# Query scale moved forward, expert-gate products spread, merge gates ahead of attention's end, unread products at the norms

## The edit

Four things. The attention scale is multiplied into the queries (into the rope table for the 8 heads, into the copy of the queries for the windowed heads), and the maximum is negated by the reduction itself, so that no scale step follows it. The 8-column expert-gate products are put between the extra gather's blocks, in another bank, and VectorE's use of them moves behind the blocks' splits. The merge's gate products no longer wait for attention's outputs, and the first two halves of their weights are split inside layer 1's attention loop and earlier at layer 0's end. At the norms after the first, two products that nothing reads precede the spread product, and three more the latent products.

```diff
-            s["gsl"], s["row"] = results(1, [7]), results(1, [6])
+            s["gsl"], s["row"] = results(1, [3]), results(1, [6])
...
-                    nc.scalar.copy(naq[:, i, 0:nq], bank[b][:, 0:nq]).then_inc(free[b], 1)
+                    nc.scalar.activation(naq[:, i, 0:nq], bank[b][:, 0:nq], ACT.Identity, scale=NA_SCALE).then_inc(free[b], 1)
...
                         nc.scalar.activation(prob[:, i % 2, qb, 0:nk * P], bank[b][:, 0:nk * P], ACT.Exp,
-                                             bias=smx[:, i % 2, 2 + qb:3 + qb], scale=scale,
+                                             bias=smx[:, i % 2, 2 + qb:3 + qb], scale=1.0,
...
                     if i + 2 < len(its):
                         softmax(i + 2)
+                    if l == 1 and i in (3, 5):
+                        half_high(2 * s0 + 16 + i // 5)
                     if (l, i) in group_at:
                         mod_rows(group_at[l, i])
+                if l == 0:
+                    half_high(2 * s0 + 16)
+                out_high(len(its) - 1)
+                if l == 0:
+                    half_high(2 * s0 + 17)
                 preload(ACT.Sigmoid)
-                half_high(2 * s0 + 16)
-                out_high(len(its) - 1)
-                half_high(2 * s0 + 17)
                 high(s0 + 9)
...
                         if kind == "na" and q0 == 0:
                             dve.wait_ge(nab_in[l], 16)
-                            link(nc.vector.scalar_tensor_tensor(out=bank[b][:, 0:S_LAT], in0=nab[:, h, qb, :], scalar=1.0 / NA_SCALE,
-                                                                in1=bank[b][:, 0:S_LAT], op0=ALU.mult, op1=ALU.add))
-                        link(nc.vector.tensor_reduce(smx[:, i % 2, qb:qb + 1], bank[b][:, 0:nk * P], AX, ALU.max))
-                        nc.vector.tensor_scalar(smx[:, i % 2, 2 + qb:3 + qb], smx[:, i % 2, qb:qb + 1], -scale, None,
-                                                ALU.mult).then_inc(max_done, 1)
+                            link(nc.vector.tensor_tensor(bank[b][:, 0:S_LAT], bank[b][:, 0:S_LAT], nab[:, h, qb, :], ALU.add))
+                        nc.vector.tensor_reduce(smx[:, i % 2, 2 + qb:3 + qb], bank[b][:, 0:nk * P], AX, ALU.max, negate=True)\
+                          .then_inc(max_done, 1)
...
                         out_low(i - 1)
-                low(s0 + 8)
+                    if l == 1 and i in (4, 6):
+                        half_low(2 * s0 + 16 + i // 5)
+                if l == 0:
+                    half_low(2 * s0 + 16)
                 out_low(len(its) - 1)
+                if l == 0:
+                    half_low(2 * s0 + 17)
                 low(s0 + 9)
...
                     if i == 1:
                         for kb in range(KB):
+                            if kb == n_unit:
+                                unit_gates()
+                                hidden(0)
                             b, was = L["gx"][kb]
                             dve.wait_ge(gxhi_done, KB * l + kb + 1)
                             unshifted(hx_lo, hx_hi, kb, b, n_ext * P).then_inc(free[b], 1)
...
-                    if i == 0:
-                        unit_gates()
-                    hidden(i)
+                    if i > 0:
+                        hidden(i)
...
+            def unread(b, n):
+
+                for _ in range(n):
+                    nc.tensor.matmul(bank[b][:, 0:256], ident[:], x[:, 0, 0:256], start=True, stop=True)
+
             def norm_spread(res, n, nt):
 
                 claim(res[1])
+                if n > 0:
+                    unread(res[1][0], 2)
                 pe.wait_ge(spread_done, n + 1)
...
                 for res in L["qlat"] + L["kvlat"]:
                     claim(res)
+                if l > 0:
+                    unread(L["qlat"][0][0], 3)
...
                 pe.wait_ge(ada_mod, ada_upto[l])
-                for b, was in L["fto"] + L["O"]:
-                    pe.wait_ge(free[b], was + 1)
                 s = s0 + N_IN + N_UP
                 for j in range(N_MERGE):
                     M = L["merge"][j]
                     for a in range(3):
                         feature_major(s, M["gate"][2 * a:2 * a + 2], nq)
                         s += 1
+                    for b, was in L["fto"] + L["O"]:
+                        pe.wait_ge(free[b], was + 1)
...
-                        b, was = L["gsl"][0]
-                        claim((b, was))
+                        if ns == 2:
+                            slot_rows(1, 512, n_unit * P)
+                        bg, wasg = L["gsl"][0]
+                        claim((bg, wasg))
                         pe.wait_ge(g4_done, l + 1)
                         pe.wait_ge(permx_done, l + 1)
-                        for u_ in range(n_unit):
-                            for t in range(nt):
-                                ins = nc.tensor.matmul(bank[b][:, 8 * u_:8 * u_ + 8], perm[:, t, u_ * P:(u_ + 1) * P],
-                                                       g48[:, t, :], start=(t == 0), stop=(t == nt - 1))
-                        ins.then_inc(full[b], 1)
-                        if ns == 2:
-                            slot_rows(1, 512, n_unit * P)
-                        else:
-                            pe.wait_ge(permx_done, l + 1)
                         for kb in range(KB):
                             claim(L["gx"][kb])
                             gather(L["gx"][kb], htok_hi, kb, 512, n_unit * P, True)
                             gather(L["gx"][kb], htok_lo, kb, 512, n_unit * P, False)
                             shifted(L["gx"][kb], kb, 512, n_unit * P)
+                            if kb < n_unit:
+                                for t in range(nt):
+                                    ins = nc.tensor.matmul(bank[bg][:, 8 * kb:8 * kb + 8], perm[:, t, kb * P:(kb + 1) * P],
+                                                           g48[:, t, :], start=(t == 0), stop=(t == nt - 1))
+                            if kb == n_unit - 1:
+                                ins.then_inc(full[bg], 1)
...
-    by_head = np.concatenate([np.ones((NOPE, T)), cos, sin], 0)
+    by_head = np.concatenate([np.ones((NOPE, T)), cos, sin], 0) * MLA_SCALE
```

More of the change, by code:

```diff
@@ L737, in softmax @@
                     kind, h, q0, k0, nk = its[i]
-                    scale = MLA_SCALE if kind == "mla" else NA_SCALE
                     for qb in range(2):
```

## The program it belongs to

```python
h   = rmsnorm(x, norm1_g) * (1 + sc1) + sh1          # sc, sh, g: from c @ w_ada
o_a = softmax(q @ k.T * MLA_SCALE) @ v               # 8 heads; q = rope(rmsnorm(q_lat) @ w_q_up)
o_b = softmax(q @ k.T * NA_SCALE + bias) @ v         # 4 heads, windowed plus context keys
o_c = fft2(u).real
g_a, g_b, g_c = split(sigmoid(h @ w_gate + b_gate))
y   = (g_a * (o_a @ w_br_mla) + g_b * (o_b @ w_br_na) + g_c * (o_c @ w_br_ft)) @ w_out
x   = x + g1 * y
h   = rmsnorm(x, norm2_g) * (1 + sc2) + sh2
x   = x + g2 * grouped_moe(h)                        # 16 experts in 4 groups, top 2 of one group
...
return rmsnorm(x_lat, final_norm_g)
```

## Baseline

| | |
|---|---|
| time, median of 3 runs | 1297.76 us (1297.61 to 1303.72) |
| profiled execution | 1297.62 us, span 1295.9 us |
| TensorE (PE) busy | 1230.4 us, 95% |
| weight loads (PEld) busy | 977.0 us, 75% |
| VectorE (DVE) busy | 868.3 us, 67% |
| ScalarE (ACT) busy | 695.1 us, 54% |
| mean granted TensorE clock | 0.978 |
| low half of a weight half chunk, L922 on DVE | x400, mean 1233 ns |
| high half of the same, L545 on ACT | x400, mean 1051 ns |
| second of the three products, tokens stationary, L1557 on PE | x512, mean 347 ns |
| row maximum of a score block, L1166 on DVE | x72, mean 598 ns |
| exponential of a score block, L744 on ACT | x72, mean 617 ns |

### Profiler output for the unedited kernel

The page is one execution under the profiler, slowest core; times in us unless marked ns, Lnnn a source line. Parts: engine busy times, 40 slices in busy tenths (PEclk is TensorE's granted clock), DMA queues, the critical chain, the costliest instruction groups (busy, mean ns, idle before and its releaser), DMA issues.

```text
span 1295.9 us, 17781 instructions
## 1 busy us (share of the span) xinstructions
PE 1230.4 (95%) x6748; PEld 977.0 (75%) x6748; DVE 868.3 (67%) x1410; ACT 695.1 (54%) x1043; POOL 14.9 (1%) x28
## 2 busy tenths in 40 slices
PE   6999999899999999999999998899789998999997
PEld 4777555588888886888888887786489996888875
DVE  5644656333443647499998996757656567899986
ACT  4433554423333334488886784435545545788863
POOL 1100000000000000000000000000000000000000
PEclk9999999999999999999999999899899999999998
DMA  9621899622222210399998993331035532799981
GB/s 362 264 98 65 324 391 383 235 98 98 98 98 98 98 65 10 123 366 369 369 367 312 335 368 130 114 128 65 1 103 190 188 137 98 283 369 369 369 302 61
DMA packets 38563, 268.98 MB, mean 208 GB/s; under 512 B 4240, under 2 KB 5392, under 8 KB 6480
## 3 DMA queue, kind: packets, MB, share of 16 engines
q1 hardware_dynamic: 37520, 263.39, 54.6%
q0 software_dynamic: 960, 4.46, 0.9%
HBM read 266.78 MB, written 1.05 MB: 207 GB/s over the span
## 4 chain that ended last, share of the span: by engine, by line
PE 85%; DVE 8%; ACT 3%; DMA 2%; issue 1%; SPq 0%; DVEq 0%; ACTq 0%; PEldq 0%
PE bank L1556 22%; PE bank L1558 22%; PE bank L1557 22%; PE bank L2021 3%; PE bank L1636 3%; PE bank L1857 2%; DVE lo L922 2%; DMA raw<-weights 2%; PE bank L1839 2%; PE bank L1814 2%; DVE smx L1166 1%; PE bank L2116 1%; PE bank L1908 1%; PE bank L2117 1%; PE bank L1749 1%
## 5 line engine op out<-in xcount | busy, mean ns | idle before, releaser
L922 DVE TENSOR_TENSOR lo<-raw,w_hi 128x1024 fp32r<-128x1024 f32 x400 | 486.8, 1233 | 221.0 <-ACT w_hi L545 216.7
L545 ACT CAST w_hi<-raw 128x1024 fp32r<-128x1024 f32 x400 | 418.1, 1051 | 274.5 <-PE bank L1558 268.3
L1556 PE MATMUL bank<-h_hi,w_hi 128*128 128x512 f32 (+1 forms) x512 | 179.3, 350 | 12.6 <-DVE o_sp L1184 8.0
L1557 PE MATMUL bank<-h_lo,w_hi 128*128 128x512 f32 (+1 forms) x512 | 177.7, 347 | 0.0
L1558 PE MATMUL bank<-h_hi,lo 128*128 128x512 f32 (+1 forms) x512 | 177.6, 347 | 0.0
L1556 PE MATMUL bank<-w_hi,h_hi 128*128 128x512 f32 (+1 forms) x320 | 126.6, 396 | 0.3 <-DVE h_lo L1408 0.2
L1558 PE MATMUL bank<-w_hi,h_lo 128*128 128x512 f32 (+1 forms) x320 | 124.2, 388 | 0.0
L1557 PE MATMUL bank<-lo,h_hi 128*128 128x512 f32 (+1 forms) x320 | 124.1, 388 | 0.0
L1556 PEld LDWEIGHTS bank<-h_hi,w_hi 128*128 128x128 f32 x512 | 99.0, 193 | 30.6 <-issue 17.5
L1558 PEld LDWEIGHTS bank<-h_hi,lo 128*128 128x128 f32 x512 | 98.8, 193 | 11.7
L1557 PEld LDWEIGHTS bank<-h_lo,w_hi 128*128 128x128 f32 x512 | 98.9, 193 | 11.2
(11 more groups left out here) (261 smaller groups left out, 1991.9 us busy)
## 6 DMA issues: line engine op xcount, KB each, us to landing
raw<-weights SPq DMA_DIRECT2D x248, 1024.0 KB, 5.0
x<-tokens SPq DMA_DIRECT2D x4, 512.0 KB, 6.6
nab<-na_bias POOLq DMA_DIRECT2D x2, 1024.0 KB, 9.2
rp<-rope POOLq DMA_DIRECT2D x2, 512.0 KB, 4.2
ft<-dft POOLq DMA_DIRECT2D x2, 512.0 KB, 5.3
out<-x SPq DMA_DIRECT2D x4, 256.0 KB, 2.5
fd<-dft POOLq DMA_DIRECT2D x2, 128.0 KB, 5.9
vec<-vectors SPq DMA_DIRECT2D x1, 176.0 KB, 2.2
```

The lines of the kernel that those rows point to most:

```text
L545: nc.scalar.copy(w_hi[:, g % N_HI, :], raw[:, ring_slot[c], o:o + HALF]).then_inc(hi_done, 1)
L922: nc.vector.tensor_tensor(lo[:, ring_slot[c], o:o + HALF], raw[:, ring_slot[c], o:o + HALF], w_hi[:, g % N_HI, :].bitcast(F32), ALU.subtra ...
L1556: nc.tensor.matmul(o, l_hi, r_hi, start=start, stop=False)
L1557: nc.tensor.matmul(o, l_hi, r_lo, start=False, stop=False)
```

## Expected

The prediction took TensorE (95% busy) to bound the kernel. Its terms, 3.4 + 3.5 + 2 + 2 + 1 + 1.5 + 2 = 15.4 us, were cut to 14 us for hand-overs, giving 1283.8 us, range 1277 to 1291.

## Timing with the edit

Run time went down by 1.4%.

The changed kernel takes 1283.33 us (median of 4 runs, 1281.95 to 1283.88), against 1300.07 us for the kernel before over all its runs beside it; the ratio estimated from the runs is 0.9864, 95% interval 0.9838 to 0.9889 (the two medians alone give 0.987). The two profiled executions, 1297.62 and 1283.59 us, differ by 14.0 us; the rest of the 16.7 us between the medians is scatter of the kernel before, whose profiled execution was one of its fastest.

What follows compares the result with a forecast made beforehand.

Steps and rivals of the forecast that it cites:

- the two ends of attention: Gate products' wait for the last attention split dropped, first weight halves converted earlier: 3.4 us in layer 0, 3.5 in layer 1.
- 2 us of clock: Gates behind attention in both layers: they begin slowly after the gap, and a shorter gap should return about 2 us.
- The score blocks: Attention blocks without the 0.15 us scale step: about 2 us left in layer 1, 1 us in layer 0.
- the two weight halves: Layer 1's attention loop: two halves of 1.23 us enter it, leaving about 2 of the 4.5 us offered.
- Layer 0's loop: Layer 0's score blocks lie mostly under TensorE work and weight loads, so 1 us was counted.
- The norms: Unread products fill waits of 1.39 and 3.10 us before spread and latent products: 2 us, last norm included.
- The expert-gate products: 28 products taking 3.47 us, spread between wide gathers: some loading hides, the following slow gathers speed up, 1.5 us.
- The feared wait for the first hidden block: Both layers: later expert-gate work makes TensorE wait; with layer 1's stretched VectorE loop, all gains return, at 1299 us.
- hand-overs: Whole kernel: some of the 15.4 us sum will be lost in these, so 14 us was forecast.

## Looking back

### Why the prediction was right

**Main cause.** The change made the kernel 16.7 us faster (1300.07 to 1283.33 us), and the largest part comes from the two ends of attention, where TensorE used to stand idle before the merge's gates. With the merge part (the dropped wait and the early split of the first two weight halves) undone in the changed kernel it takes 1295.0 us, 11.6 us more; with the merge part alone the kernel before comes down to 1293.0, 7.5 us less. In the traces the gap before the gates shrank from 4.5 to 1.2 us in layer 0 and from 3.5 to nothing in layer 1, and the gates behind it were 1.4 us shorter in each layer because they ran at the upper clock: 9.7 us together. The 6.9 us of gap and the 1.4 us in layer 1 show in every trace that has both edits. The 1.4 us in layer 0 do not: in three other kernels with both edits the clock fell there all the same, and layer 0's gates took 34.4 to 35.3 us, against 34.2 before and 32.8 in the changed kernel.

**The size of the ends was right, the reason only half.** The prediction said that the gates wait 4.54 and 3.50 us for the last attention split, and counted 3.4 + 3.5 us for dropping that wait, with 2 us of clock; the traces show 3.3, 3.6 and 2.8. (It read the clock from a product of 0.63 us against a mean of 0.35 that mixes products of 256 and 512 columns; one of 512 takes 0.39 us at the upper clock.) But the wait was long because VectorE split two weight halves (2.44 us) before the 0.42 us split on which TensorE waited. With the wait alone put back, the kernel took 1286.1 us and the gates waited only 1.8 and 1.3 us; with the late halves alone put back, 1287.6 us; with both, 1295.0. Either edit alone would have removed most of the gap, and neither can be priced by itself.

**The score blocks were mis-sized in two terms that partly cancelled.** The prediction offered 4.5 us for the missing scale step in layer 1 and took back 2.5 for the two weight halves that enter the same VectorE loop. The halves cost nothing that shows: without them the loop took 52.6 and 52.7 us in two kernels, with them 52.7, and with the scale step 55.9 either way. The loop gained 3.3 us between the two traces. Of that, 1.2 us fell in the first eight items, at the full clock in both kernels: 0.4 us ahead of the first value products, 0.2 in each of the next two pairs of items, where value products followed each other at 7.72 us before and follow at 7.51 now, and 0.4 in the last pair. It is only 0.2 us a pair in the middle because there TensorE takes over as the limit. The chain of waits of the changed kernel over one such pair (start us, us, what):

```profile
896.27 1.95 PE bank L1872 x16
898.22 1.02 PE bank L1854 x8
899.24 1.72 PE bank L1829 x4
900.96 0.87 PE bank L1854 x8
901.83 1.72 PE bank L1829 x4
903.55 0.22 issue
903.77 1.95 PE bank L1872 x16
```

Nothing but TensorE is left on it, so a further cut on VectorE would be worth nothing in these items. The rest, 2.0 us, came in the windowed items, where the clock was low for 6.8 us before and for 3.4 us after (0.94 to 0.97 over the loop). With the missing clock share taken off the loops of four kernels, about 1.4 us remain for the step, an estimate. Layer 0's loop gained the 1.0 us that was forecast: it took 113.2 to 113.6 us in the three kernels with the step, 112.1 to 112.7 in the five without. With the scale step put back the kernel took 1289.5 us, 6.1 more; its profiled execution was the slowest of four (1293.8 us), and its loop also had a lower clock (0.89).

**The norms came out near the forecast, by a route that held only once.** Counted were 2 us. At layer 1's norm the spread product took 1.13 us instead of 2.04, the latents began at a granted 1.00 instead of 0.63, and the stretch took 77.4 us instead of 80.7. In the five kernels with the unread products it took 77.4 to 79.4 us, in the three without them 80.7 to 80.9. They did not keep the clock up each time: in three of the five it still fell in this stretch, for 3.4 to 6.8 us, against 10.2 us in the three without. At the last norm nothing was gained: the clock had already fallen before the norm's sums, and the stretch took 11.3 us against 10.1 before and 10.8 without the products. Taking them all out cost 2.0 us, though the intervals of the two kernels overlap.

**The expert-gate products gave less than the 1.5 us counted, and gave it by the clock.** From the row product ahead of them (`diag` by `ones`) to the end of layer 0's extra gather it was 21.9 us before and is 21.2 now (518.68 to 540.6, 514.69 to 535.9). In the kernel before the clock fell 2.9 us into the block of 8-column products and stayed low for 3.4 us. In the kernel with the merge part alone, which has the block too, it fell 3.5 us from the block's start, just behind its end, and the stretch took 21.9 us; in the six kernels with the products spread it did not fall, and all of them took 21.2. So of the two reasons given, hidden loading and faster gathers behind the products, the second shows. Against it stands a new wait. The 3.47 us of the block used to cover ScalarE's copy of that row; without it TensorE waits for the copy, 0.57 us in layer 0 and 1.5 us in layer 1, where the same stretch took 10.2 us before and after. Layer 0's wait:

```profile
517.01 0.95 PE L2036 MATMUL bank<-perm,htok_hi 128*128 128x384 f32 x4 [0.57 <-ACT sbr L882]
```

No run changed this part alone, so its share of the time is read from the traces only. The feared wait for the first hidden block did not come: no wait of TensorE on it shows in the changed kernel.

**What was given back.** The forecast deducted 1.4 us for hand-overs. The traces show other losses: 1.2 us ahead of layer 0's first score (granted clock 0.99 before, 0.97 after), 2.3 us at layer 0's second norm, 0.9 between the merge of layer 1 and the last norm, and 1.2 at the last norm. The second of them has the same products in the same order. In the kernel before, the clock fell 4.8 us into its narrow products and stayed low for 3.4 us; in the changed kernel it fell 2.2 us into them and stayed low for 10.2 us. The Trainium skill, "TensorE: Matmul & The Clock Gate", section "What's actually happening", says that the gate's rhythm runs free of the kernel's start, so that the same code meets a change of clock at different places; the trace agrees, with 4.8 and 2.2 us for the same products. The loss follows no part of the change. Two kernels with the merge part and without the unread products took 13.6 us (the changed kernel without these products) and 15.8 us (the kernel before with the merge part alone); two with the unread products took 13.8 us (the wait alone put back) and 15.3 us (the merge part undone). A rebuild can gain or lose the same 2 us.

**Luck in the sum.** The forecast of 1283.8 us lies 0.5 us from the measured 1283.33, closer than its terms were. Between the traces the ends of attention gave 9.7 us for 8.9 counted, the score blocks 4.3 for 3, the norms 2.1 for 2 and the expert-gate products 0.7 in layer 0 for 1.5 in all; the clock alone moved single stretches by up to 2.3 us either way. And the forecast took 14 us off the first median of the kernel before, 1297.76 us, where the median of all its runs is 1300.07 and the gain 16.7.

### What to carry to other kernels

When a tensor engine waits at the end of a stage, look at what stands ahead of the releasing instruction in its own engine's queue: the split it waited for took 0.42 us, and 2.44 us of other work stood before it. Move that work to an earlier place, drop the wait where it is not needed, and look at the clock of the products behind the gap: in layer 1 it came back in every kernel with a shorter gap, in layer 0 only in some. Where a cheaper step on one engine shortens a chain, price it only until the next engine is the limit; here that was 0.2 us a pair in the middle of layer 1's loop. Compare stretches of two kernels with the granted clock beside each, and of more kernels where traces exist, or a change of 2 us will be given to the wrong part.

### What the runs showed of the hardware

The scatter of one kernel goes with the granted clock. Ten runs of the kernel before with the merge part alone lie between 1289.2 us at a mean granted clock of 0.979 and 1305.6 us at 0.963, while the changed kernel's four stand at 0.983 and within 2 us. The Trainium skill, "TensorE: Matmul & The Clock Gate", section "HAM oscillation — how this bites in real kernels", prices lost clock as the slow time by the share of clock that is missing. By that page an estimate for 0.016 of 1300 us is 21 us; the runs show 16.4; why it is less is not shown.

The clock can fall while TensorE is busy without a gap: at layer 0's second norm it went to 1.2 GHz during products of 1, 16 and 128 columns that followed each other, when TensorE had been busy for all of the 10.3 us before the fall in the changed kernel and all of 11.5 us in the kernel before. In the two kernels with layer 0's block of 28 expert-gate products of 8 columns it also fell 2.9 and 3.5 us from the block's start, after more than 10 us without a gap. Busy time in the profile is therefore no sign that the upper level is kept.
